# Loading each gate-up weight chunk of a mixture-of-experts stage as two half chunks

### Which function is being tuned?

```python
# D_MODEL = D_EXPERT = 1024, N_EXPERTS = 32; w_gate_up[e] is 1024 x 2048, w_down[e] 1024 x 1024
def expert_block(args):
    xb, e = args                                   # rows of the tokens of expert e
    gu = xb @ w_gu[e] + b_gu[e]
    g_lin = jnp.minimum(gu[:, 0::2], SWIGLU_LIMIT)
    up = jnp.clip(gu[:, 1::2], -SWIGLU_LIMIT, SWIGLU_LIMIT)
    act = (up + 1.0) * (g_lin * jax.nn.sigmoid(SWIGLU_ALPHA * g_lin))
    return act @ w_down[e] + b_down[e]
```

### What was edited?

A gate-up chunk is loaded by two issues in place of one. Each brings 4 KB for every partition, one half of the row of 8 KB, into its half of the slot, and each raises the slot's semaphore by 16; TensorE waits for both. The order of the chunks, the slots, the down chunks and the computation stay as they are.

```diff
--- before.py
+++ after.py
@@ -167,9 +167,22 @@
     return (n + FIRST) % NSLOT
 
 
+GATE_UP = {gate_up_chunk(j, k) for j in range(NE) for k in range(8)}
+
+
+def chunk_count(n):
+
+    return 32 if n in GATE_UP else 16
+
+
 def chunk_loaded(n):
 
-    return _loads[chunk_slot(n)] + 16 * (n // NSLOT + 1)
+    return _loads[chunk_slot(n)] + sum(chunk_count(m) for m in range(n % NSLOT, n + 1, NSLOT))
+
+
+def over_count(c):
+
+    return 32 if c < 8 else 16
 
 
 def numbered(stages):
@@ -525,7 +538,9 @@
                 elif n >= NSLOT:
                     sp.wait_ge(c_free, n - NSLOT + 1)
                 if k < 8:
-                    sp.dma_start(ring[:, s, :], wgu[ds(e, 1), k, :, :].rearrange("o p n -> p (o n)")).then_inc(loaded[s], 16)
+                    for h in range(2):
+                        sp.dma_start(ring[:, s, h * D:(h + 1) * D],
+                                     wgu[ds(e, 1), k, :, h * D:(h + 1) * D].rearrange("o p n -> p (o n)")).then_inc(loaded[s], 16)
                 else:
                     sp.dma_start(ring[:, s, :].rearrange("p (k n) -> p k n", k=2),
                                  wdn[ds(e, 1), k - 8, :, :, :].rearrange("o p k n -> p (o k) n")).then_inc(loaded[s], 16)
@@ -556,7 +571,10 @@
                         s = chunk_slot(c)
                         sp.wait_ge(c_free, o * 12 + (NMAIN - NSLOT + c + 1))
                         if c < 8:
-                            sp.dma_start(ring[:, s, :], wgu[ds(e, 1), c, :, :].rearrange("o p n -> p (o n)")).then_inc(loaded[s], 16)
+                            for h in range(2):
+                                sp.dma_start(ring[:, s, h * D:(h + 1) * D],
+                                             wgu[ds(e, 1), c, :, h * D:(h + 1) * D].rearrange("o p n -> p (o n)")
+                                             ).then_inc(loaded[s], 16)
                         else:
                             sp.dma_start(ring[:, s, :].rearrange("p (k n) -> p k n", k=2),
                                          wdn[ds(e, 1), c - 8, :, :, :].rearrange("o p k n -> p (o k) n")).then_inc(loaded[s], 16)
@@ -1455,14 +1473,14 @@
                     gate_up_bias(0)
                     pe.wait_ge(e_overx, o + 1)
                     for c in range(8):
-                        pe.wait_ge(loaded[chunk_slot(c)], o * 16 + (chunk_loaded(NMAIN - NSLOT + c) + 16))
+                        pe.wait_ge(loaded[chunk_slot(c)], o * over_count(c) + (chunk_loaded(NMAIN - NSLOT + c) + over_count(c)))
                         gate_up(ring[:, chunk_slot(c), :], xT[:, 0, c, 0:CAP], c == 7).then_inc(c_free, 1)
                     turn(j)
                     pe.wait_ge(e_aT, j + 1)
                     pe.wait_ge(e_y, j)
                     down_bias(0)
                     for c in range(4):
-                        pe.wait_ge(loaded[chunk_slot(8 + c)], o * 16 + (chunk_loaded(NMAIN - NSLOT + 8 + c) + 16))
+                        pe.wait_ge(loaded[chunk_slot(8 + c)], o * over_count(8 + c) + (chunk_loaded(NMAIN - NSLOT + 8 + c) + over_count(8 + c)))
                         down(ring[:, chunk_slot(8 + c), :], c, aT).then_inc(c_free, 1)
                 with pe.Else():
                     pe.wait_ge(s_route, 1)
```

### Where does the old version spend its time?

One profiled execution on the slowest core, in us unless ns is written; L12 is line 12 of the kernel. 1 busy time (PEld: TensorE's weight loads), 2 busy tenths in 40 slices (PEclk: granted clock), 3 DMA queues, 4 the chain that ended last, 5 costly groups with the idle time before them and its releaser, 6 DMA issues.

```text
span 1564.5 us, 19437 instructions
## 1 busy us (share of the span) xinstructions
PE 1413.0 (90%) x7035; PEld 614.0 (39%) x7035; DVE 399.2 (26%) x946; ACT 302.2 (19%) x540; POOL 122.0 (8%) x217
## 2 busy tenths in 40 slices
PE   6997999977999999999999999999999999988870
PEld 4455556544655533333323333333333322322210
DVE  1525676743342710110110100111010010001005
ACT  2225565556311110000000000100000000000001
POOL 1000122122210000000000000000000000000003
PEclk9999999989999999999999998999999999999995
DMA  8764576667487399999999999999999999999984
GB/s 290 252 207 146 198 263 215 197 234 243 160 332 194 137 356 416 418 418 419 415 418 419 418 415 419 359 375 411 417 418 418 417 416 419 418 416 417 419 331 151
DMA packets 128593, 524.22 MB, mean 335 GB/s; under 512 B 20465, under 2 KB 21202, under 8 KB 95730
## 3 DMA queue, kind: packets, MB, share of 16 engines
q1 hardware_dynamic: 107842, 464.42, 75.0%
q0 software_dynamic: 15984, 51.92, 10.1%
q10 hardware_dynamic: 4672, 6.64, 1.3%
HBM read 506.79 MB, written 16.14 MB: 334 GB/s over the span
## 4 chain that ended last, share of the span: by engine, by line
PE 62%; DMA 15%; SPq 12%; DVE 5%; ACT 3%; issue 2%; ACTq 1%; POOL 0%; POOLq 0%; DVEq 0%
PE psum L911 58%; DMA ring<-in_w_down 10%; SPq L530 8%; PE psum L914 5%; DMA ring<-in_w_gate_up 4%; SPq L528 4%; ACT arena L651 1%; DVE arena L2097 1%; DMA ring<-expert_rows,rowi 0%; ACTq L594 0%; DVE arena L1597 0%; DVE arena L1638 0%; DVE arena L1639 0%; DVE arena L1636 0%; DVE arena L2103 0%
## 5 line engine op out<-in xcount | busy, mean ns | idle before, releaser
L911 PE MATMUL psum<-ring,arena 128*64 128x512 f32 (+2 forms) x3664 | 854.7, 604 | 38.3 <-DMA ring<-in_w_down 20.4
L911 PEld LDWEIGHTS psum<-ring,arena 128*64 128x64 f32 (+2 forms) x3664 | 253.1, 137 | 566.2 <-issue 444.9
L911 PE MATMUL psum<-arena 128*32 128x128 f32 (+9 forms) x1982 | 323.6, 353 | 22.2 <-DVEq L1642 14.7
L911 PEld LDWEIGHTS psum<-arena 128*32 128x32 f32 (+3 forms) x1982 | 163.5, 143 | 193.8 <-issue 158.2
L2042 DVE TENSOR_SCALAR arena<-psum 128x256 f32<-128x256 f32 x66 | 24.9, 419 | 663.0 <-PE psum L911 663.0
L911 PE MATMUL psum<-arena,ring 128*128 128x288 f32 (+2 forms) x544 | 139.4, 414 | 12.0 <-ACT arena L683 7.1
L911 PEld LDWEIGHTS psum<-arena,ring 128*128 128x128 f32 x544 | 103.8, 206 | 42.2 <-issue 7.8
L867 POOL DMA_DIRECT2D expert_rows<-arena x66 | 34.9, 534 | 1018.8 <-ACT arena L793 1018.8
L447 POOL DMA_DIRECT2D ring<-in_cache_v x128 | 69.1, 540 | 362.7 <-issue 350.6
L651 ACT ACTIVATE arena<-psum 128x512 f32<-128x512 f32 x128 | 69.7, 595 | 141.0 <-PE psum L914 141.0
L914 PE MATMUL psum<-cst,ring 128*128 128x128 f32 x512 | 72.2, 285 | 11.0 <-ACT arena L651 9.7
(11 more groups left out here) (262 smaller groups left out, 523.5 us busy)
## 6 DMA issues: line engine op xcount, KB each, us to landing
ring<-in_w_gate_up SPq DMA_DIRECT2D x256, 1024.0 KB, 19.7
ring<-in_w_down SPq DMA_DIRECT2D x128, 1024.0 KB, 22.3
ring<-in_cache_v POOLq DMA_DIRECT2D x128, 256.0 KB, 4.4
ring<-in_cache_k SPq DMA_DIRECT2D x128, 256.0 KB, 4.0
expert_rows<-arena POOLq DMA_DIRECT2D x66, 128.0 KB, 5.7
ring<-in_w_in SPq DMA_DIRECT2D x8, 1024.0 KB, 16.4
ring<-in_w_gate SPq DMA_DIRECT2D x8, 1024.0 KB, 7.4
expert_rows<-arena POOLq DMA_DIRECT2D x1, 4864.0 KB, 32.5
```

Of the source, the lines that this page charges most:

```text
L911: return nc.tensor.matmul(out, lhsT=a, rhs=b, start=start, stop=stop, skip_group_check=True)
```

### How fast was the old version?

| What | Before |
|---|---|
| time, median of three runs (lowest to highest) | 1564.44 us (1562.19 to 1568.38) |
| the profiled execution: its own time, its span | 1566.09 us, 1564.5 us |
| TensorE matmul busy | 1413.0 us, 90% of the span |
| TensorE weight load busy | 614.0 us, 39% |
| VectorE, ScalarE, GpSimd busy | 399.2, 302.2, 122.0 us |
| moved by DMA | 524.22 MB in 128,593 packets, 335 GB/s on average |
| gate-up chunks: issues, median from issue to landing | 256 of 1024 KB, 19.7 us |
| down chunks: issues, median from issue to landing | 128 of 1024 KB, 22.3 us |
| first gate-up issue, last down issue | 444.1 us, 1500.8 us |

### What was predicted before the run?

The prediction took the DMA engines streaming expert weights as the bound: 18 us for shorter runs, less perhaps 1 us of slack, plus 3 us for second completions, 20 us in all. It forecast 1584 us, 8 in 10 between 1572 and 1600.

### Faster or slower?

Run time went up by 1.4%.

The change made the kernel slower: 1586.47 us, median of four runs (1584.03 to 1587.89), beside 1563.7 us for the kernel before; the ratio is 1.0139 (95% interval 1.0112 to 1.0165). Timed again beside more runs of the kernel before (1564.15 us), it took 1584.45 us, ratio 1.0119 (1.0103 to 1.0135). The profiled execution took 1587.89 us, with a span of 1586.3 us against 1564.5 us.

A forecast was written before the change was run, and what follows sets the result against it.

The forecast's parts named there:

- The stream of weights sets the pace, and the run length sets the stream's rate: Expert stream, about 560 to 1516 us: 0.073 us more for each gate-up chunk in 4 KB runs, 18 us for some 245.
- main rival: Down rows' place in memory gives 409 GB/s; halves stream at 421, time stays 1564 us; chance of within 0.5% was 0.12.
- What the slack hides: Around expert 14, where TensorE is the slower one for a while, slack hides perhaps 1 us of the added time.
- The price of a second transfer: Gate-up chunks in the stream: a second completion for each chunk adds 3 us, a guess that no row prices.
- SyncE has time for its issues: In the expert stream SyncE has time for twenty issues in 31 us; two halves bring nothing earlier.
- The sum: Over the expert stream: 18 us for runs, perhaps 1 us hidden, 3 us for second completions, 20 us in all.

The follow-up runs named there:

- run 394: Gate-up chunks in 4 KB runs by one transfer, against the kernel before: 1580.13 us, ratio 1.0091; 394 is its GB/s from 900 to 1100 us, not a number of a run.

### Why was the prediction right?

**The stream of weights sets the pace, and the run length sets the stream's rate: right, and the main cause.** With the gate-up chunks cut into 4 KB runs alone, one transfer each, the kernel took 1580.13 us against 1566.4 us (ratio 1.0091), about 14 us of the 19 to 22 us that the ratios of the change's two timings give, and its step for an expert (from one expert's row store to the next, where the stream sets the pace), 31.26 us, was that of the changed kernel; the kernel before has 30.7 us. The prediction read the price from the old kernel itself, whose last gate-up arrivals ran at 421 GB/s and whose down arrivals, already in runs of 4 KB, at 409 GB/s: 0.073 us for a chunk. Measured it is 0.56 us for eight chunks, 0.07 us. Its main rival, that 409 GB/s belongs to the down matrix's place in memory, fell: with the down chunks put into 8 KB runs the kernel got faster, 1557.21 us (ratio 0.9954), at 422 GB/s.

**What the slack hides: mis-sized.** The prediction took 18 us for the runs and let the stretch around expert 14, where TensorE is the slower one, hide 1 us. With the 4 KB runs alone the time from the first expert's row store to the last grew by 14.8 us. From 900 to 1100 us the kernel before moves 396 of 418 GB/s, that run 394 of 410: the engines stand still for about 200 x 22 / 418 = 10.5 us before and 200 x 16 / 410 = 7.8 us with the short runs, so some 2.7 us of the longer transfers go into time that was idle. That is an estimate, and it nearly closes the gap from 18 less 14.8.

**The price of a second transfer: a guess of 3 us that came out near, while the reason given for it doesn't show.** With two transfers for each chunk but runs of 8 KB (even partitions, then odd), the kernel took 1569.49 us against 1564.15 us, ratio 1.0032 (1.0020 to 1.0043), so 3 to 7 us; 3.4 us of it lie between the first and the last row store. The prediction took it for the completions. The rate stayed at 418 GB/s, so 256 more completions cost the stream nothing that can be seen. What appears is a delay of 0.6 to 0.7 us in every second expert, in steps that hold one more instruction fetch on the DMA engines: SyncE's program is longer by the second issues, and the fetches on queue 14 between 560 and 1520 us rise from 14 to 19, with 0.7 us each about 3.5 us. The times at which the 16 engines report show what the delay is: with each such fetch late in the stream one engine falls back by 0.5 to 0.7 us against the mean, and the chunk waits for it. At the end of the stream that engine is 4.5 us behind, 2.3 us in the kernel before, so by this estimate about 2.2 of the 3.4 us are seen there. That the fetch holds the engine up is an inference from their coming together: the trace doesn't say which engine a fetch ran on, and no run moved the fetches alone. The kernel before has delays of this kind too, fewer of them: one of its late steps takes 31.55 us, without a fetch on queue 14 but with one on queue 8 where its last engine falls back by 0.7 us.

**SyncE has time for its issues: right.** Its queue's share of the chain of waits rose from 12% to 33%, but the DMA share is full wherever the stream sets the pace, and with two transfers of 8 KB runs the rate is 418 GB/s.

**The sum.** The two parts run alone, 14.8 us and 3.4 us by the row stores, make the 18.2 us that the change costs there; by the ratios 0.91% and 0.32% beside 1.19% and 1.39% of its two timings. The forecast of 20 us for the stream was a little high against 18.2 us, and 18.7 us in the second profile: the hidden time was put 2 us too low. The forecast of 1584 us lies 0.45 and 2.5 us under the two timings, 1584.45 and 1586.47 us; that it came so close is in part luck, since the hidden time pulls one way and what lies outside the stream the other. In the first profile 3.4 us lie ahead of the first gate-up issue. In the second it is 0.25 us, but all four profiled kernels with two transfers have that issue later (444.35 to 447.45 us) than all four with one (442.3 to 444.1 us), which the prediction had no term for and no run explains.

### What carries over to other kernels?

Where the DMA engines are busy all the time, count the runs and not only the bytes: here each run costs its engine about 9 ns beside its bytes, so rows should come as one piece per partition (8 KB and not two of 4 KB), and two neighbouring rows can be made one piece if the operand on the other side is put into the same order. Look for a stretch of the same trace that already has the shape a change brings; its rate prices the change better than a rule does. A transfer that is cut should still reach over all partitions: cut into partitions 0 to 63 and 64 to 127 it cost this kernel over 670 us, cut into even and odd ones about 5 us.

### What did the runs show of the hardware that was not expected?

A transfer of 512 KB to the lower or the upper 64 partitions runs at about half the rate: the kernel with this cut took 2288.17 us and moved 231 GB/s, with even and odd partitions it took 1569.49 us and moved 418 GB/s, with equal sizes, runs and number of transfers. A packet of 8 KB took 615 ns at the median with the one cut and 311 ns with the other. The Trainium skill, page "SBUF — State Buffer", section "Door 1: The DMA port swizzle", says that the rate depends on how many of 16 ports the partitions reach: bits 2 to 4 and bit 6 of the partition's number choose the port, so partitions 0 to 63 reach eight of them, and 64 to 127 the other eight. By that rule the even partitions reach all 16. This case's traces agree, with packets that take twice as long in the one cut and not in the other.

The cost of a run is a straight line over runs of 8, 4 and 2 KB: 9 ns each, from steps of 30.41, 30.70, 31.26 and 32.45 us for an expert. The Trainium skill, page "DMA: Bandwidth & Descriptors", section "Bandwidth", advises transfers of 1 MiB or more; here two transfers of 512 KB kept the rate of 418 GB/s as long as their runs were 8 KB, so where the engines never lacked work the size of a transfer was not what counted.

An instruction fetch of about 8 KB (0.16 MB in 19 packets) goes together with 0.6 to 0.7 us of delay in the stream, though its share of the engines in that step is 0.1%. The mean rate of the long step is the same 410 GB/s; what falls back is one engine of the 16, and with two transfers for each chunk it does so again at each such fetch late in the stream, from 1.65 us behind the mean to 4.47 us over five steps with such a fetch, while the mean of the 16 keeps its pace. So one engine that lags sets the time of every chunk, and the mean share and rate don't show it. The Trainium skill, page "Runtime: NRT & Kernel Launch", section "Instruction fetch mechanics", calls the cost of such a refill mostly hidden; it speaks of the sequencer that is refilled and not of the transfers beside it, and these traces show a delay in those.
